# A mixture-of-experts layer: expert weights W1 loaded in two 4 MB pieces instead of four of 2 MB, with a ring of eight slots in neighbouring pairs

**Profiler page.** The page is one execution under the profiler, slowest core; times in us unless marked ns, Lnnn a source line. Parts: engine busy times, 40 slices in busy tenths (PEclk is TensorE's granted clock), DMA queues, the critical chain, the costliest instruction groups (busy, mean ns, idle before and its releaser), DMA issues.

```text
span 1222.5 us, 13824 instructions
## 1 busy us (share of the span) xinstructions
PE 1164.3 (95%) x5622; PEld 547.3 (45%) x5622; DVE 340.4 (28%) x659; ACT 282.0 (23%) x403; POOL 205.3 (17%) x64
## 2 busy tenths in 40 slices
PE   9999999999999999999999999999999999999996
PEld 8888898986333333333333333333333333333332
DVE  2861374024222222222222222222222222222222
ACT  6754445452111111111111111111211111111112
POOL 7976877840000000000000000000000000000000
PEclk9999999999999999999999999999999999999999
DMA  9644545758999999999999999999999999999994
GB/s 331 220 161 157 190 164 203 255 210 353 429 393 429 428 427 426 428 429 429 429 428 428 429 429 429 428 429 429 429 428 428 428 428 428 429 429 429 428 428 200
DMA packets 53947, 453.29 MB, mean 371 GB/s; under 512 B 6327, under 2 KB 6909, under 8 KB 29341
## 3 DMA queue, kind: packets, MB, share of 16 engines
q1 hardware_dynamic: 53840, 452.85, 89.9%
q10 hardware_dynamic: 76, 0.02, 0.0%
HBM read 451.81 MB, written 1.05 MB: 370 GB/s over the span
## 4 chain that ended last, share of the span: by engine, by line
PE 75%; DMA 13%; DVE 8%; issue 2%; ACT 2%; DVEq 0%; POOL 0%; SPq 0%; POOLq 0%
PE ps L1672 30%; PE ps L1708 16%; PE ps L1272 13%; DMA late<-in_w_e 9%; PE ps L1649 4%; DMA raw<-in_w_e 3%; PE ps L1316 3%; DVE shared L1220 2%; DVE shared L1217 2%; DVE shared L1214 2%; PE ps L1697 2%; PE ps L1475 1%; PE ps L1658 1%; DVE shared L1215 1%; ACT shared L763 1%
## 5 line engine op out<-in xcount | busy, mean ns | idle before, releaser
L1672 PE MATMUL ps<-late,shared 128*64 128x512 f32 x1200 | 267.6, 596 | 4.5 <-DMA late<-in_w_e 4.3
L455 POOL TENSOR_TENSOR pairs<-raw,pairs 128x2048 fp32r<-128x2048 f32 x42 | 197.3, 4710 | 68.5 <-ACT pairs L535 68.4
L1190 DVE TENSOR_TENSOR rows<-ps,rows 128x512 f32<-128x512 f32 x128 | 79.5, 684 | 413.0 <-PE ps L1649 413.0
L1672 PEld LDWEIGHTS ps<-late,shared 128*64 128x64 f32 x1200 | 82.6, 137 | 175.2 <-issue 164.3
L757 ACT ACTIVATE shared<-shared 128x512 f32<-128x512 f32 x32 | 20.1, 629 | 538.9 <-DVE shared L1214 538.9
L1272 PE MATMUL ps<-pairs,hT 128*128 128x512 f32 x576 | 133.7, 392 | 0.0
L1272 PEld LDWEIGHTS ps<-pairs,hT 128*128 128x128 f32 x576 | 107.5, 188 | 22.7 <-issue 0.7
L1672 PE MATMUL ps<-raw,shared 128*64 128x512 f32 x496 | 112.8, 597 | 1.8 <-DMA raw<-in_w_e 1.8
L1708 PE MATMUL ps<-late,shared 128*64 128x512 f32 x496 | 110.5, 595 | 2.5 <-ACT shared L763 2.5
L1214 DVE TENSOR_SCALAR shared<-ps 128x512 f32<-128x512 f32 x32 | 22.1, 692 | 291.8 <-PE ps L1672 291.8
L535 ACT ACTIVATE pairs<-raw 128x2048 fp32r<-128x2048 f32 x42 | 80.4, 1918 | 63.3 <-PE ps L1272 34.2
(11 more groups left out here) (218 smaller groups left out, 979.8 us busy)
## 6 DMA issues: line engine op xcount, KB each, us to landing
late<-in_w_e SPq DMA_DIRECT2D x106, 2048.0 KB, 27.6
raw<-in_w_e SPq DMA_DIRECT2D x42, 2048.0 KB, 26.6
extra<-in_w_e SPq DMA_DIRECT2D x22, 2048.0 KB, 25.8
shared<-in_w_e SPq DMA_DIRECT2D x22, 2048.0 KB, 27.3
raw<-in_w_in SPq DMA_DIRECT2D x18, 1024.0 KB, 5.1
raw<-in_w_xk SPq DMA_DIRECT2D x4, 1024.0 KB, 5.3
raw<-in_w_mix_out SPq DMA_DIRECT2D x4, 1024.0 KB, 5.0
raw<-in_w_xv SPq DMA_DIRECT2D x4, 1024.0 KB, 5.1
```

The lines of the kernel that those rows point to most:

```text
L455: g.tensor_tensor(low, raw_half(m), high, ALU.subtract).then_inc(s["low_made"], 1)
L1190: V.tensor_tensor(rows[:, t, c], ps[:, SCATTER_BANKS[k], :], rows[:, t, c], ALU.add).then_inc(s[f"y_added{k}"], 1)
L1672: last = M.matmul(ps[64 * j:64 * j + 64, HIDDEN_BANKS[h], :], xeT[:, c % 2 * W1_SUB + part, j0:j0 + SLOTS], w[:, h * D + j * HALF:h * D + ...
```

**Timings so far.**

| | us |
|---|---|
| median of three runs | 1224.75 |
| the profiled execution | 1224.3 |
| its span, first to last instruction | 1222.5 |
| TensorE busy | 1164.3 |
| DMA queue of SyncE | 89.9% of 16 engines' span, 452.85 MB |
| mean granted TensorE clock | 0.998 |

**Computes.**

```python
def expert_block(args):
    xblk, e = args
    hcat = xblk @ w1[e] + b1[e]                    # w1[e]: 1024 x 2048
    glu = jnp.minimum(hcat[:, :D_FF_EXPERT], SWIGLU_LIMIT)
    lin = jnp.clip(hcat[:, D_FF_EXPERT:], -SWIGLU_LIMIT, SWIGLU_LIMIT)
    act = (lin + 1.0) * glu * jax.nn.sigmoid(SWIGLU_ALPHA * glu)
    return act @ w2[e] + b2[e]                     # w2[e]: 1024 x 1024
```

**Modification.**

- W1 comes in two chunks of 4 MB, each 512 rows, so that a partition reads four neighbouring rows in one run of 32 KB. W2 stays in two chunks of 2 MB. An expert is four DMAs.
- The ring has eight units of 2 MB in four neighbouring pairs: `extra` with the first 4096 columns of `shared` (both are now cut from one tensor `space`), `raw`, pairs 0 and 1, pair 2 with `hT`. The slot of `memT` is unused. A W1 chunk takes both units of a pair, a W2 chunk one unit. Three pair places go to an expert, so its place in the ring comes round after four experts. A W1 chunk waits until both of its units were used: the first one of an expert for the end of the expert two before (`y_filled`), the second for the first W1 chunk of the expert before; W2's for the second W1 chunk of the expert before.
- The first loads: all of `vm11`, `sc3` and `ao3` are waited for before the first W1 chunk of expert 0; the second waits for the last split (`low_made` at 42); W2's first for `x210`, its second for the first half of `x211`; the first of expert 1 for `x211`.
- Four experts are written out, and four unrolled in the loop, which runs seven times.
- The last product of the activation, its transposes and ScalarE's copy are each done in two halves, the second half's transposes in the second hidden bank; W2's first products wait for the first half alone.
- b2 is loaded four times, onto four groups of 32 partitions, and the gates are transposed for all 128 columns, so that the four products of `output_biases` lie on four different groups of rows. For that TensorE waits for the second stage of the gate table.
- The trip count takes one VectorE operation fewer.

```diff
-W1_SUB, W2_SUB = 2, 4
+W1_SUB, W2_SUB = 4, 4
 W1_CHUNKS, W2_CHUNKS = DC // W1_SUB, DC // W2_SUB
 CHUNKS = W1_CHUNKS + W2_CHUNKS
-N_CHUNK_SLOTS = 9
-FIRST_EXPERTS, UNROLL = 2, 6
-FIRST_CHUNKS = FIRST_EXPERTS * CHUNKS
-MIN_LOOPS = (N_EXP - FIRST_EXPERTS) // UNROLL
-MAX_LOOPS = (ROUNDS * N_EXP - FIRST_EXPERTS) // UNROLL
-assert FIRST_EXPERTS + MIN_LOOPS * UNROLL == N_EXP and FIRST_EXPERTS + MAX_LOOPS * UNROLL == ROUNDS * N_EXP
-assert UNROLL * CHUNKS % N_CHUNK_SLOTS == 0
-LOADS_PER_SLOT = UNROLL * CHUNKS // N_CHUNK_SLOTS
+UNIT_OF, UNITS, N_UNITS = (0, 2, 4, 5), 6, 8
+FIRST_EXPERTS, UNROLL = 4, 4
+LOOPS_PER_ROUND = N_EXP // UNROLL
+MIN_LOOPS = LOOPS_PER_ROUND - 1
+MAX_LOOPS = ROUNDS * LOOPS_PER_ROUND - 1
+assert W1_CHUNKS == W2_CHUNKS == 2 and UNROLL * UNITS == 3 * N_UNITS
...
+ACT_BANKS = [PUT_BANK, HIDDEN_BANKS[1]]
...
-        extra = sb("extra", [P, CHUNK])
+        space = sb("space", [P, CHUNK + 13 * 1024])
+        extra, shared = space[:, 0:CHUNK], space[:, CHUNK:CHUNK + 13 * 1024]
...
-        b2 = carve(D, N_EXP)
+        b2 = carve(D)
...
-        pair_order = [m % N_PAIR_SLOTS for m in range(HALVES - N_PAIR_SLOTS, HALVES)]
         hT_slot, memT_slot = N_PAIR_SLOTS, N_PAIR_SLOTS + 1
-
-        chunk_slots = ([late_slot(memT_slot), extra[:], shared[:, 0:CHUNK], raw_slot(1), raw_slot(0)]
-                       + [late_slot(q) for q in pair_order] + [late_slot(hT_slot)])
-        assert len(chunk_slots) == N_CHUNK_SLOTS and 2 * PIECE_HALF == CHUNK == 2 * DC * T
-        assert (HALVES - N_RAW_SLOTS) % N_RAW_SLOTS == 2
-
-        def slot_of(c, step_is_first):
-            return (c if step_is_first else FIRST_CHUNKS + c) % N_CHUNK_SLOTS
-
-        def w1_part(c, i, step_is_first):
-            return chunk_slots[slot_of(c, step_is_first)][:, i * HALF_CHUNK:(i + 1) * HALF_CHUNK]
-
-        def w2_part(c, i, step_is_first):
-            return chunk_slots[slot_of(c, step_is_first)][:, i * D:(i + 1) * D]
+        slot_pairs = [space[:, 0:2 * CHUNK], raw[:, 0:2 * CHUNK], late[:, 0:2 * CHUNK], late[:, 2 * CHUNK:4 * CHUNK]]
+        assert len(slot_pairs) * 2 == N_UNITS and 2 * PIECE_HALF == CHUNK == 2 * DC * T
+        assert [m % N_PAIR_SLOTS for m in range(HALVES - N_PAIR_SLOTS, HALVES)] == [0, 1, 2] and hT_slot == 3
+
+        def unit_of(k, c):
+
+            return UNITS * k + UNIT_OF[c]
+
+        def chunk_of(unit):
+
+            return unit // UNITS, (0, 0, 1, 1, 2, 3)[unit % UNITS]
+
+        def slot_of(k, c):
+            unit = unit_of(k, c) % N_UNITS
+            first = unit % 2 * CHUNK
+            return slot_pairs[unit // 2][:, first:first + (2 * CHUNK if c < W1_CHUNKS else CHUNK)]
+
+        def loads_of(k, c):
+
+            unit = unit_of(k, c)
+            return unit // N_UNITS + 1 if unit % 2 == 0 else unit // (3 * N_UNITS) + 1
+
+        def loads_per_loop(k, c):
+            return 3 if unit_of(k, c) % 2 == 0 else 1
...
-                k = c % CHUNKS
-                if k < W1_CHUNKS:
-                    rows_ = a["w_e1"][0, e, k * W1_SUB * P:(k + 1) * W1_SUB * P, :]
+                if c < W1_CHUNKS:
+                    rows_ = a["w_e1"][0, e, c * W1_SUB * P:(c + 1) * W1_SUB * P, :]
                     return rows_.rearrange("(p i) n -> p (i n)", i=W1_SUB)
-                k -= W1_CHUNKS
-                rows_ = a["w_e2"][0, e, k * W2_SUB * P:(k + 1) * W2_SUB * P, :]
+                c -= W1_CHUNKS
+                rows_ = a["w_e2"][0, e, c * W2_SUB * P:(c + 1) * W2_SUB * P, :]
                 return rows_.rearrange("(p i) n -> p (i n)", i=W2_SUB)
 
-            def load_chunk(c, e, step_is_first=False):
-                slot = slot_of(c, step_is_first)
-                sp.dma_start(chunk_slots[slot], chunk_source(c, e)).then_inc(chunk_full[slot], 16)
+            def load_chunk(k, c, e):
+
+                sp.dma_start(slot_of(k, c), chunk_source(c, e)).then_inc(chunk_full[unit_of(k, c) % N_UNITS], 16)
+
+            def units_were_used(i, k, c):
+
+                last = unit_of(k, c) + (1 if c < W1_CHUNKS else 0)
+                v, b = chunk_of(last - N_UNITS)
+                chunk_was_used(v if i is None else i * UNROLL + v, b)
...
-                    sp.dma_start(b2, a["b_e2"][0]).then_inc(s["b2_in"], 16)
+                    for q in range(4):
+                        sp.dma_start(b2[N_EXP * q:N_EXP * (q + 1), :], a["b_e2"][0]).then_inc(s["b2_in"], 16)
 
             filled(sp, "vm11")
-            load_chunk(0, 0, True)
             filled(sp, "sc3")
-            load_chunk(1, 0, True)
             filled(sp, "ao3")
-            load_chunk(2, 0, True)
-            sp.wait_ge(s["low_made"], HALVES - 2)
-            load_chunk(3, 0, True)
+            load_chunk(0, 0, 0)
             sp.wait_ge(s["low_made"], HALVES)
-            load_chunk(4, 0, True)
+            load_chunk(0, 1, 0)
             filled(sp, "x210")
-            load_chunk(5, 0, True)
+            load_chunk(0, 2, 0)
+            sp.wait_ge(s["first_half_used"], len(PIECES))
+            load_chunk(0, 3, 0)
             filled(sp, "x211")
-            load_chunk(6, 1, True)
-            load_chunk(7, 1, True)
-            load_chunk(8, 1, True)
-            for c in range(N_CHUNK_SLOTS, FIRST_CHUNKS):
-                before = c - N_CHUNK_SLOTS
-                chunk_was_used(before // CHUNKS, before % CHUNKS)
-                load_chunk(c, c // CHUNKS, True)
+            load_chunk(1, 0, 1)
+            for k in range(1, FIRST_EXPERTS):
+                for c in range(CHUNKS):
+                    if (k, c) != (1, 0):
+                        units_were_used(None, k, c)
+                        load_chunk(k, c, k)
             sp.wait_ge(s["trips_made"], 1)
             n = sp.value_load(trips[0:1, 0:1], min_val=MIN_LOOPS, max_val=MAX_LOOPS)
             with sp.Fori(0, n) as i:
                 for k in range(UNROLL):
                     e = sp.snap((i * UNROLL + (FIRST_EXPERTS + k)) % N_EXP)
                     for c in range(CHUNKS):
-                        m = k * CHUNKS + c
-                        before = FIRST_CHUNKS + m - N_CHUNK_SLOTS
-                        chunk_was_used(i * UNROLL + before // CHUNKS, before % CHUNKS)
-                        load_chunk(m, e)
+                        units_were_used(i, FIRST_EXPERTS + k, c)
+                        load_chunk(FIRST_EXPERTS + k, c, e)
...
-                sc.wait_ge(s["actT_filled"], v + 1)
-                A.activation(actT, ps[:, PUT_BANK, :].rearrange("p (a b) -> p a b", a=4), ACT.Copy).then_inc(
-                    s["actT_made"], 1)
+                for h in range(2):
+                    sc.wait_ge(s["actT_filled"], v * 2 + (h + 1))
+                    A.activation(actT[:, 2 * h:2 * h + 2, :],
+                                 ps[:, ACT_BANKS[h], 0:2 * P].rearrange("p (a b) -> p a b", a=2), ACT.Copy).then_inc(
+                        s["actT_made"], 1)
...
-            V.tensor_scalar(stat[0:1, 105:106], stat[0:1, 104:105], 1.0, float(MIN_LOOPS), ALU.add,
-                            ALU.mult).then_inc(s["cnt_mul"], 1)
+            V.tensor_scalar(stat[0:1, 105:106], stat[0:1, 104:105], float(LOOPS_PER_ROUND), float(MIN_LOOPS), ALU.mult,
+                            ALU.add).then_inc(s["cnt_mul"], 1)
             ve.wait_ge(s["cnt_mul"], 1)
-            V.tensor_tensor(stat[0:1, 106:107], stat[0:1, 105:106], stat[0:1, 100:101], ALU.add).then_inc(s["cnt_mul"], 1)
-            ve.wait_ge(s["cnt_mul"], 2)
-            V.tensor_copy(trips[0:1, 0:1], stat[0:1, 106:107]).then_inc(s["trips_made"], 1)
+            V.tensor_copy(trips[0:1, 0:1], stat[0:1, 105:106]).then_inc(s["trips_made"], 1)
...
-                V.tensor_tensor(act_by_part, in_rows(lin), in_rows(sig), ALU.mult).then_inc(s["act_made"], 1)
+                for h in range(2):
+                    i = slice(2 * h, 2 * h + 2)
+                    V.tensor_tensor(act_by_part[:, :, i], in_rows(lin)[:, :, i], in_rows(sig)[:, :, i], ALU.mult).then_inc(
+                        s["act_made"], 1)
...
-                t, j = k // 2, k % 2
-                M.matmul(ps[:, SCATTER_BANKS[k], :], gateT[:, t * P:(t + 1) * P], b2[:, j * HALF:(j + 1) * HALF],
+                t, j, q = k // 2, k % 2, slice(N_EXP * k, N_EXP * (k + 1))
+                M.matmul(ps[:, SCATTER_BANKS[k], :], gateT[q, t * P:(t + 1) * P], b2[q, j * HALF:(j + 1) * HALF],
                          start=True, stop=False, skip_group_check=True)
 
-            def chunk_arrived(i, c, step_is_first):
-                turn = c if step_is_first else FIRST_CHUNKS + c
-                loads = 16 * (turn // N_CHUNK_SLOTS + 1)
-                pe.wait_ge(chunk_full[turn % N_CHUNK_SLOTS],
-                           loads if step_is_first else i * (16 * LOADS_PER_SLOT) + loads)
+            def chunk_arrived(i, k, c, step_is_first):
+                n = 16 * loads_of(k, c)
+                pe.wait_ge(chunk_full[unit_of(k, c) % N_UNITS],
+                           n if step_is_first else i * (16 * loads_per_loop(k, c)) + n)
...
```

(36 more changed lines are left out.)

7 lines of the change are left out of this document (3 added, 4 removed).

**Effect.** The kernel needs nearly the same time, 0.38% more.

The changed kernel takes 1229.5 us (1228.32 to 1230.81, eight runs) against 1224.59 us, a ratio of 1.0038 with a 95% interval of 1.0028 to 1.0048: slower by 4.9 us. The span of the profiled execution went from 1222.5 to 1227.6 us.

The account below looks back on a forecast made before the run. Full DMA engines were taken to bound the kernel, with TensorE's work after the last W1 landing. Stream 7.1 - 1.9 - 3.8 = 1.4 plus tail 3.0 took the span from 1222.5 to 1226.9, making 1228.7 us; range 1223.5 to 1233.5.

Parts of the forecast that it names:

- The head: First weight loads: ten 2 MB units have landed at 318.0 instead of 311.0 us, +7.1 us.
- the refill that waits for 4 MB: Expert 1's second W1 load, issued at 305.5 after 32 products, lands 1.5 us later than an unbroken queue would give.
- The drains: Early experts' stream: 2.4 us lost before to a nearly empty queue; a later stream loses only 0.5, so -1.9 us.
- Wider reads: W1 loads: 32 KB runs halve the packets, each with 8 ns fixed cost, saving 0.128 us an expert, -3.8 us.
- Fewer, larger DMAs: Weight loads: a DMA adds nothing visible while others are queued, so 64 fewer give 0.
- the sum of the stream: Weight stream's end: head 7.1, drains -1.9 and wider reads -3.8 make it 1.4 us later.
- The tail: After the last W1 landing: 32 products instead of 16 cost +3.5 us, the split activation gives -0.5, together +3.0.
- A: Rival, W1 loads: wider reads save 10.2 us in place of 3.8, W1 at 435.6 GB/s, making it faster; chance 0.11.
- B: Rival, head: refill loses nothing, drains cost nothing, activation gives 0.8; 1226.4 us, no measurable difference; chance 0.20.
- C: Rival, W1 loads: wider runs are cut into 16 KB packets and do nothing, 1232.5 us; chance 0.14.
- D: Rival, experts 2 to 5: the ring runs dry early, each losing 1.5 us, 1234.2 us; chance 0.07.
- The 1266 us for W1 at 404 GB/s: Rival, W1 loads: W1 reads slower, like 2 KB runs, costing 1.2 us an expert; chance 0.02, outside the range.

Follow-up runs that it names:

- e3: The kernel before with a ring of eight 2 MB slots instead of nine, four experts written out and four unrolled: 1229.35 us, ratio 1.0037 to before.
- e7: The changed kernel with expert 1's second W1 chunk issued as two 2 MB DMAs, the first one earlier: 1226.93 us, ratio 1.0016 to before.
- e4: The kernel before with only the halved activation and b2 and gates on four row groups; ring, chunks and loads as before: 1221.36 us, ratio 0.9969.
- e8: The changed kernel with the activation whole and the bias products on one row group, leaving ring, chunks and 32 KB runs: 1230.53 us, ratio 1.0048 to before.
- e1: The changed kernel with each 4 MB W1 load issued as two 2 MB DMAs of 16 KB runs, both awaited together: 1233.68 us, ratio 1.0069 to before.
- e2: The changed kernel with W1 loads cut into two 2 MB DMAs of 16 KB runs, each half awaited separately: 1230.62 us, ratio 1.0042 to before.
- e5: The changed kernel with the activation's last product, transposes and ScalarE's copy whole again: 1229.66 us, ratio 1.0034 to before.
- e6: The changed kernel with four last experts written out and the very last W1 chunk in two separately awaited 2 MB DMAs: 1228.61 us, ratio 1.0029.
- e10: The changed kernel with expert 1's second W1 chunk and both W1 chunks of the last expert in two 2 MB DMAs: 1226.53 us, ratio 1.0009.

**Why the prediction was right, and where its steps were not.**

The forecast was 1228.7 us, the result 1229.5, and for the profiled execution it had +4.4 us of span where +5.1 were measured. Head, packets and tail came as worked out. Between them two errors of opposite sign, one of 0.8 and one of 1.7 us, partly cancel, and that is luck.

- **The head, +7.1.** Right. The issue at 305.5 came at 305.61, and the eleventh 2 MB start 7.1 us later than before (317.2 against 310.1). The ring's missing slot alone makes it 5.4 (e3), and the refill that waits for 4 MB was put at 1.5 and measured 2.0 (e7).
- **The drains, -1.9.** Too small, and the reason is half of it. From the eleventh 2 MB to expert 4 the lag falls from 7.1 to 4.1 us; 0.3 of that are wider packets, so the drains gave 2.7 (2.2 in the second traces). "With a stream 7 us later against the same TensorE, slots come free before the queue runs dry" has e7 for it, where a stream 2 us earlier loses 1.2 of them again in the drains. e3 speaks against its being enough: with a ring smaller by a slot and a stream 5.4 us later the drains are nearly as deep. TensorE is not the same either: it is 3 us earlier at experts 1 and 2, by the bias products (2.6, put at 2) and the activation, and e4 shows that this alone closes the drains of the kernel before, 2.2 us. How the changed kernel's 2.7 divide between the two stays open, since e8, which was to tell, has a fall of the clock in its trace. The prediction had both terms on the page and gave the gain to the first.
- **Wider reads, -3.8.** Right: 3.6 us from expert 4 to 31, 0.133 us an expert against 0.128, and e1 gives it back in full. One slip stands in the working: 84 and 618 ns are 81 and 612 multiplied by the share, not divided by it. Per engine there are 16 packets and two completion marks fewer; a mark's own record is 9 ns, so a packet's fixed cost is (133 - 18)/16 = 7.2 ns. The Trainium skill (DMA: Bandwidth & Descriptors, Why small descriptors are slow) would have 3.5 by the estimate in the prediction; the measurement decides for 7.
- **Fewer, larger DMAs, 0.** Right in the sum. The 2.0 us that the prediction takes from the Trainium skill (DMA: Bandwidth & Descriptors, Anatomy of one DMA) are that page's fit for DMAs issued from GpSimd; those here are issued by SyncE, so the 428 GB/s do not contradict the page.
- **What the sum of the stream lacked.** At expert 4 the stream is 4.1 us late (4.8 by the steps), at expert 31 0.5, but the last W1 release is 2.2 late, not 1.4. The difference is the distance of the last landing to the start of expert 31's loads, 23.6 instead of 21.9 us, for which the prediction had no term. The section at the end has what is known of it.
- **The tail, +3.0.** Right: 29.1 us from the last release, as forecast, with 3.4 for the products (7.13 against 3.70 up to VectorE) and -0.4 for the activation (4.07 against 4.50 from VectorE's first operation to W2). e2 and e5 confirm both. "As long as TensorE waits there" was the right condition; e6 and e10 show how near it was: TensorE waited 0.7 us.
- **The rivals.** A falls: with W1 at 435.6 GB/s the long window would read 433, and it reads 431. In B the refill was the wrong way round, 2.0 us and not 0. C falls with e1 and with the 8,192 packets fewer. D did not occur in the changed kernel; e8 has one drain of 376 GB/s near its place, with the clock's share in it. The 1266 us for W1 at 404 GB/s would by the prediction's own steps be nearer to 1268; nothing hangs on it.

**What to carry over.**

When transfers bound a kernel and fill a ring, count the bytes in hand when the consumer starts, and the size of the piece that must be released or must land whole: here one slot fewer cost 4.8 us, and 32 products behind one 4 MB landing instead of 16 cost 3.4 us, while the better packets gave back 3.6. A faster consumer can still pay in such a kernel, through the slots it returns in the first experts (2.2 us in e4) and in the work behind the last landing (0.5). Cutting a load finer at the end helps only as far as the consumer is not itself behind by its own work.
